# Two of four split-half entries hold the first raw pieces of the output projection during the value stage

## What was changed

In the value stage gate halves from the fifth on use entries 0 and 1 of the split ring in turn. Entries 2 and 3 of `w_high` and of `w_low` (8 KB a partition each, together) become the landing space of pieces 0 and 1 of the output projection; both loads stand at kt = 4 in the order, behind a wait for the fourth gate half. A half is split for the turn two earlier than before: turn kt splits gate half kt + 2 up to turn 7 and kt + 1 from turn 9. The last turn splits half 0 of the output projection; halves 1 to 3 are split between that turn and the gate copy and y products. The loads behind them in the order move up by two pieces.

```diff
+RING_SLOTS = 2
...
+def ring_entry(n):
+
+    few = HALVES * W_GATE + SPLITS <= n < HALVES * W_OUT0
+    return n % (SPLITS // 2 if few else SPLITS)
...
+        if kt == 4:
+            order += [(late.pop(0), SLOTS + LATE_SLOTS + LAST_SLOTS + n) for n in range(RING_SLOTS)]
         if kt >= 4 and kt % 2 == 0:
             order.append((late.pop(0), SLOTS + kt // 2 - 2))
...
+ENTRY = [ring_entry(n) for n in range(HALVES * W_END)]
+USED_BEFORE = [max([m + 1 for m in range(n) if ENTRY[m] == ENTRY[n]], default=0) for n in range(HALVES * W_END)]
+IN_RING = (HALVES * W_OUT0 + 2, HALVES * W_OUT0 + 3)
...
 def split_in(kt):
 
-    return SPLITS + kt if kt < GATE_TRANSPOSED + 2 else SPLITS + kt - 1 if kt > GATE_TRANSPOSED + 2 else None
+    return None if kt < 2 else kt + 2 if kt < GATE_TRANSPOSED + 2 else kt + 1 if kt > GATE_TRANSPOSED + 2 else None
...
+        with ExitStack() as first_pieces:
+            sb("high_entries", [P, SPLITS // 2, PART], F32, first_pieces)
+            in_high = sb("in_high", [P, PIECE], F32, first_pieces)
+            sb("low_entries", [P, SPLITS // 2, PART], F32, first_pieces)
+            in_low = sb("in_low", [P, PIECE], F32, first_pieces)
...
+                elif late >= LATE_SLOTS + LAST_SLOTS:
+                    sp.wait_ge(w_used, HALVES * W_GATE + SPLITS)
...
-                wait(act, w_used, n - SPLITS + 1)
-                nc.scalar.copy(wh[:, n % SPLITS, :], raw_part(w, i)).then_inc(w_hi, 1)
+                wait(act, w_used, USED_BEFORE[n])
+                if n in IN_RING:
+                    act.wait_ge(w_lo, n - 1)
+                nc.scalar.copy(wh[:, ENTRY[n], :], raw_part(w, i)).then_inc(w_hi, 1)
...
+            for i in range(1, SPLITS):
+                w_high(HALVES * W_OUT0 + i)
             for c in range(len(CHUNKS)):
                 y_high(c)
...
+            for i in range(1, SPLITS):
+                w_low(HALVES * W_OUT0 + i)
             gate_copy(1)
             for c in range(len(CHUNKS)):
                 y_of(c)
...
-                    if w > W_OUT0 or i >= SPLITS - 1:
+                    if w > W_OUT0 or i >= SPLITS:
```

More of the change, by code:

```diff
@@ L190, in trunk @@
         ring = sb("ring", [P, SLOTS, PIECE])
-        wh = sb("w_high", [P, SPLITS, PART], F32R)
-        wl = sb("w_low", [P, SPLITS, PART], F32R)
+        with ExitStack() as splitting:
+            wh = sb("w_high", [P, SPLITS, PART], F32R, splitting)
+            wl = sb("w_low", [P, SPLITS, PART], F32R, splitting)
+        with ExitStack() as first_pieces:
[3 more added lines that the diff above has]
+            in_low = sb("in_low", [P, PIECE], F32, first_pieces)
+            in_ring = (in_high, in_low)
+        sb("halves", [P, 2 * SPLITS * PART])
         with ExitStack() as layer0:
@@ L258, in trunk @@
         ps = ctx.enter_context(nc.psum_tensor("ps", [P, 8, 512], F32))
-        landed = [sem(f"landed{i}") for i in range(SLOTS + LATE_SLOTS + LAST_SLOTS)]
+        landed = [sem(f"landed{i}") for i in range(SLOTS + LATE_SLOTS + LAST_SLOTS + RING_SLOTS)]
         params_landed, mask_landed = sem("params_landed"), sem("mask_landed")
@@ L306, in slot @@
                 return late_ring[:, i - SLOTS, :]
-            return (last_a, last_u)[i - SLOTS - LATE_SLOTS][:, :]
+            if i < SLOTS + LATE_SLOTS + LAST_SLOTS:
+                return (last_a, last_u)[i - SLOTS - LATE_SLOTS][:, :]
+            return in_ring[i - SLOTS - LATE_SLOTS - LAST_SLOTS][:, :]
         def wait_landed(engine, what):
@@ L313, in low_part @@
         def low_part(engine, n, w, i):
-            return engine.tensor_tensor(wl[:, n % SPLITS, :], raw_part(w, i), wh[:, n % SPLITS, :].bitcast(F32), ALU.subtract)
+            return engine.tensor_tensor(wl[:, ENTRY[n], :], raw_part(w, i), wh[:, ENTRY[n], :].bitcast(F32), ALU.subtract)
         def raw_part(w, i):
@@ L1002, in wide @@
                     last = nc.tensor.matmul(ps[0:Q, bank, :], (xs_low if product == 1 else xs_high)[:, kt, :],
-                                            (wl if product == 2 else wh)[:, n % SPLITS, columns],
+                                            (wl if product == 2 else wh)[:, ENTRY[n], columns],
                                             start=kt == 0 and product == 0, stop=kt == KT - 1 and product == 2)
@@ L1015, in wide_end @@
                     columns = slice(WIDE * k, WIDE * (k + 1))
-                    last = three(ps[0:OWN, bank, :], high, low, wh[:, n % SPLITS, columns], wl[:, n % SPLITS, columns],
+                    last = three(ps[0:OWN, bank, :], high, low, wh[:, ENTRY[n], columns], wl[:, ENTRY[n], columns],
                                  i == HALVES - END_HALVES and k == 0, i == HALVES - 1 and k == PART_KT - 1)
@@ L1026, in wide_own @@
                     for part in (wh, wl):
-                        last = nc.tensor.matmul(ps[0:2 * OWN, bank, :], xs[:, kt, :], part[:, n % SPLITS, WIDE * k:WIDE * (k + 1)],
+                        last = nc.tensor.matmul(ps[0:2 * OWN, bank, :], xs[:, kt, :], part[:, ENTRY[n], WIDE * k:WIDE * (k + 1)],
                                                 start=kt == 0 and part is wh, stop=kt == PART_KT * end - 1 and part is wl)
```

## The program it belongs to

```python
def stick_breaking_mixer(xn, w_in, w_out):
    q, k, v, gate = jnp.split(xn @ w_in, 4, axis=-1)          # 512 x 2048 each, 16 heads of 128
    ...
    z = einsum('bqhd,bkhd->bhqk', q, k) * scale
    a = where(strict, exp(log_beta + between), 0.0)           # stick-breaking weights
    o = einsum('bhqk,bkhd->bqhd', a, v)
    return (o * silu(gate)) @ w_out
def short_conv_mixer(xn, w_in, conv_w, conv_b, w_out):
    b_gate, c_gate, u, gate = jnp.split(xn @ w_in, 4, axis=-1)
    y = depthwise_conv(c_gate * u, conv_w) + conv_b           # 3 taps
    return (b_gate * y * silu(gate)) @ w_out
# layer 0: x = x + stick_breaking_mixer(rmsnorm(x)); layer 1: x = x + short_conv_mixer(rmsnorm(x))
```

## Where the time went without the edit

| what | before |
|---|---|
| median of 3 runs | 641.84 us (641.57 to 641.85) |
| the profiled execution's own time | 642.24 us |
| its span on the slowest core (639.2 to 640.5 on the eight) | 640.5 us |
| TensorE busy | 618.6 us, 97% |
| VectorE busy | 339.7 us, 53% |
| ScalarE busy | 293.8 us, 46% |
| chain that ended last | PE 83%, DVE 9%, DMA 4%, ACT 3% |
| read from memory | 177.48 MB |

### Its profile

How to read it: one execution, slowest core, us unless ns; L and a number is a source line. 1 busy time by engine, 2 the same in 40 slices (tenths; PEclk the granted TensorE clock), 3 DMA queues, 4 the chain that set the end, 5 groups by cost and what they waited for, 6 DMA issues and landing times.

```text
span 640.5 us, 10130 instructions; the slowest of 8 cores (639.2 to 640.5 us)
## 1 busy us (share of the span) xinstructions
PE 618.6 (97%) x4370; PEld 548.4 (86%) x4370; DVE 339.7 (53%) x449; ACT 293.8 (46%) x356; POOL 1.2 (0%) x9
## 2 busy tenths in 40 slices
PE   6999999999999999999999999999999999999787
PEld 5555999999999999999999855689999999999553
DVE  4787433356454352222222289972655554654997
ACT  4665325545338162222222277853444443344584
POOL 0000000000000000000000000000000000000000
PEclk8999999999999999999999999999999999999799
DMA  8999999669419833888579999999999999999970
GB/s 243 335 346 336 322 313 323 193 175 297 186 39 317 304 135 133 260 262 265 188 243 306 292 331 342 337 345 338 336 328 346 339 336 343 333 337 340 344 256 16
DMA packets 30735, 178.65 MB, mean 279 GB/s; under 512 B 3228, under 2 KB 7452, under 8 KB 10268
## 3 DMA queue, kind: packets, MB, share of 16 engines
q1 hardware_dynamic: 30320, 177.29, 83.9%
q10 hardware_dynamic: 372, 0.73, 0.4%
HBM read 177.48 MB, written 0.52 MB: 278 GB/s over the span
## 4 chain that ended last, share of the span: by engine, by line
PE 83%; DVE 9%; DMA 4%; ACT 3%; issue 1%; SPq 1%; DVEq 0%; ACTq 0%
PE ps L1210 18%; PE ps L1002 15%; PE ps L1170 10%; PE ps L1108 10%; PE ps L1027 10%; PE ps L1089 9%; PE ps L1185 8%; DVE w_low L314 6%; DMA ring<-w_wide 4%; PE ps L1136 2%; PE ps L1124 1%; ACT w_high L435 1%; PE ps L1034 1%; ACT softplus_sb L482 0%; DVE z_masked L717 0%
## 5 line engine op out<-in xcount | busy, mean ns | idle before, releaser
L314 DVE TENSOR_TENSOR w_low<-ring,w_high 128x1024 fp32r<-128x1024 f32 x102 | 121.3, 1221 | 100.7 <-ACT w_high L435 100.7
L435 ACT CAST w_high<-ring 128x1024 fp32r<-128x1024 f32 x102 | 103.2, 1046 | 103.8 <-PE ps L1002 51.6
L314 DVE TENSOR_TENSOR w_low<-late_ring,w_high 128x1024 fp32r<-128x1024 f32 x60 | 71.2, 1219 | 45.2 <-ACT w_high L435 45.0
L435 ACT CAST w_high<-late_ring 128x1024 fp32r<-128x1024 f32 x60 | 61.0, 1047 | 50.1 <-PE ps L1027 33.6
L1108 PE MATMUL ps<-qp,x_halves 128*128 128x288 f32 (+2 forms) x528 | 78.3, 297 | 0.0
L1185 PEld LDWEIGHTS ps<-u,ring 128*128 128x128 f32 x512 | 68.6, 191 | 3.0
L1108 PEld LDWEIGHTS ps<-qp,x_halves 128*128 128x128 f32 x528 | 69.1, 190 | 0.1
L1185 PE MATMUL ps<-u,ring 128*128 128x72 f32 x512 | 66.9, 266 | 0.0
L1170 PE MATMUL ps<-a,x_split 128*128 128x288 f32 x480 | 66.4, 295 | 0.0
L1170 PEld LDWEIGHTS ps<-a,x_split 128*128 128x128 f32 x480 | 65.5, 188 | 0.8
L706 DVE SCALAR_TENSOR_TENSOR qp<-ps,prm,qp 128x360 fp32r<-128x360 f32 (+1 forms) x48 | 29.6, 618 | 63.8 <-ACT qp L462 63.7
(11 more groups left out here) (132 smaller groups left out, 682.8 us busy)
## 6 DMA issues: line engine op xcount, KB each, us to landing
ring<-w_wide SPq DMA_DIRECT2D x51, 1024.0 KB, 19.2
late_ring<-w_wide SPq DMA_DIRECT2D x29, 1024.0 KB, 20.4
ring<-w_k SPq DMA_DIRECT2D x16, 1024.0 KB, 14.7
ring<-w_v SPq DMA_DIRECT2D x16, 1024.0 KB, 9.3
late_ring<-w_n SPq DMA_DIRECT2D x16, 1024.0 KB, 19.7
ring<-w_n SPq DMA_DIRECT2D x13, 1024.0 KB, 18.5
ring<-w_g SPq DMA_DIRECT2D x8, 1024.0 KB, 8.0
last_a<-w_wide SPq DMA_DIRECT2D x5, 1024.0 KB, 22.4
```

What stands on the lines that cost most here:

```text
L314: return engine.tensor_tensor(wl[:, n % SPLITS, :], raw_part(w, i), wh[:, n % SPLITS, :].bitcast(F32), ALU.subtract)
L435: nc.scalar.copy(wh[:, n % SPLITS, :], raw_part(w, i)).then_inc(w_hi, 1)
```

## A guess before measuring

TensorE, working without gaps in the value stage, was taken as the bound, every added wait lengthening the kernel: 641.8 + 5 (value piece wait) + 2.8 (y products) = 649.6, plus about 1 for slow stretches: 650.5 us, range 646 to 655.

## Timing with the edit

Run time went up by 2.5%.

| | before | changed |
|---|---|---|
| time, median | 641.85 us (641.57 to 642.85) | 658.82 us (657.37 to 659.32) |
| ratio | | 1.0253, 95% interval 1.024 to 1.0266 |
| spans of the eight cores | 639.2 to 640.5 us | 650.2 to 657.6 us |
| value stage, first to last `weighted_x` product | 129.6 us on each core | 136.2 to 143.2 us |
| from there to the first y product | 9.5 to 9.6 us | 12.7 us |

The change makes the kernel slower, by 17 us. The loss is in the value stage and at the start of the output projection; the 226 us behind them kept their length. In a few executions the cores of one die ran at a lower clock and the time was more than 40 us longer; all ratios, and the times given for e4 and e5, leave these out.

The account below looks back on a forecast made before the run.

Parts of the forecast that it names:

- Value piece 9 is issued only after a gate half's split, and TensorE waits about 5 us: Value stage: piece 9 issued at 313.2 us, shortest landing 6.0 us, products due at 314.6, so TensorE waits 4.6, about 5.
- A slow stretch of TensorE behind the new idle times, up to 3 us each, adds about 1 us on average: Behind the new idle times: matmuls of 0.63 us instead of 0.39, up to 3 us each, about 1 on average.
- The y products start 3.3 us later, and 2.8 us of it stay lost: Output projection start: three splits push y products from 367.39 to about 370.7; one more ready half leaves 2.8 us lost.
- The early loads bring little: Two raw pieces loaded earlier: no TensorE wait behind 420 us ends in a transfer, so 2 MB head start shortens nothing.
- One number for all cores: Whole kernel: a single forecast time of 650.5 us, range 646 to 655, with no term for spread between cores.

Follow-up runs that it names:

- e4: Kernel before, with only the sync queue waiting for two more halves' split before reusing the slots of gate pieces 4 and 5: 658.71 us against 643.36, ratio 1.024.
- e5: Changed kernel with identity matmuls filling the waits, 6 ahead of value products 8 and 22 ahead of 9: 654.26 and 654.79 us against 642.63 for the kernel before.

## Review

### Why the prediction missed

The change took the kernel from 641.85 to 658.82 us where 650.5 (646 to 655) was forecast. The main cause is the late return of raw gate pieces: their slots take value pieces 7 and 9, so value piece 9 was issued at least 25 us later than before (29 on the slowest core), and value piece 8, which stands behind piece 7 in the order, some 17 us later. TensorE waited 3.2 to 6.4 us by core for pieces 8 and 9 and then ran at half its clock for a while, which cost another 2.7 to 8.1 us. With the value pieces put into other slots, all else of the change kept, the kernel took 647.79 us and the value stage its old 129.6 us; with nothing but a late return of two gate pieces put into the old kernel it took 658.71 us (643.36 for the old kernel beside both). What is left, about 4 us, comes from the splits of the output projection that now stand ahead of the y products: with these alone moved in the old kernel it took 647.54 us.

On the slowest core the 18.0 us of added span divide as follows, in the terms of the forecast: waits for value pieces 5.5 (forecast 5), the splits ahead of the y products 2.6 net (forecast 2.8), the lower clock 9.5 (forecast 1), and 0.4 before the value stage.

- **Value piece 9 is issued only after a gate half's split, and TensorE waits about 5 us.** Right. The wait was 4.19 us on the slowest core and 3.2 to 5.3 us on the others.
- **No other value piece was named.** Missed. Value piece 7 also took the slot of a late gate piece. It was issued at 287.8 us and landed in time, but a gate piece, a piece of the output projection and value piece 8 had queued up behind it, and piece 8, issued at 290.9 (273.8 before), landed 16 us later. On four of the eight cores that was a wait of 0.8 to 1.3 us. The page "DMA: Bandwidth & Descriptors" of the Trainium skill (Issuing engines are not separate DMA queues) says that DMAs, whichever engine starts them, run on the same 16 DMA engines and interleave. The trace agrees as far as one issuing engine can show it: of four 1 MB loads issued within 3.5 us the first landed after 7.2 us and the last after 16.2, where one issued behind an idle queue took 6.2.
- **A slow stretch of TensorE behind the new idle times, up to 3 us each, adds about 1 us on average.** This is the step that failed. The mechanism was named and its size was off: on the slowest core the clock cost 8.1 us in the value stage (3.25 + 4.0 at half speed and 0.8 in partly slow windows), more than the waits there, and 1.4 us more in the output projection. Over the eight cores it cost 4.7 us on average in the value stage, as much as the waits. The slow stretch came behind the wait for piece 9 on every core, and on the slowest core behind the 1.3 us wait too. With matmuls of the identity put into the waits the clock stayed at 1.00 and the kernel took 654.26 and 654.79 us (642.63 for the kernel before beside it), though the pieces came no earlier. The page "TensorE: Matmul & The Clock Gate" of the Trainium skill (HAM oscillation — how this bites in real kernels) tells of a kernel in which TensorE waits 3 to 5 us for each transfer and starts the next stretch slow. The trace agrees for the wait of 4.19 us, with a granted clock of 0.50 behind it; the wait of 1.31 us is shorter than the waits that the Trainium skill tells of there, and 0.50 followed it as well.
- **The y products start 3.3 us later, and 2.8 us of it stay lost.** Right for the splits: the y products started 3.1 us later on all cores, and the one more ready half took away a wait of 0.5 us. What came on top belongs to the clock: behind the 2.90 us of new idle time the first y products took 0.63 us each for 3.5 us, and the loss of this part grew to 4.0 us, on two cores to 4.8.
- **The early loads bring little.** Right. With them and with timely value pieces the ratio to the kernel before was 1.0074, without them and with the same late y products 1.0072.
- **One number for all cores.** The forecast had no term for the spread between cores, and the time is that of the slowest. The eight spans went up by 13.5 us on average (639.8 to 653.3), and the slowest of them by 17.1 (640.5 to 657.6), because the waits and the slow stretches fell unevenly. Even the average core lost more than the 8.7 us forecast.

### What to carry to other kernels

Where loads are issued in one order, a buffer that is given back later holds up every load behind it, not only the one that takes its place: follow each slot to its next user and compare the new release with the time at which that user is needed. A wait put into a stage where TensorE was never idle is to be priced with the slow stretch behind it; here that stretch cost about as much as the wait on the average core and more than the wait on the slowest. Filling the waits with idle matmuls, with nothing else changed, gave back about 5 us of 17. Putting the loads into slots that come free in time gave back the whole loss of the value stage. Two loads moved ahead brought nothing measurable here, where no later wait of TensorE ended in a transfer.

### What the runs showed of the hardware

- The granted clock fell to 0.50 behind an idle time of 1.31 us on one core of the changed kernel (and stayed there for some 6.5 us), while on cores 0, 2 and 4 waits of 0.76 to 1.05 us in the same place were followed by matmuls at full speed. The length of the wait alone does not decide it: with the late return alone in the old kernel, a wait of 1.62 us in that place was followed by a granted clock of 1.00 from 309 to 318 us on core 4 and of 0.62 on core 3.
- Matmuls of the identity that left at most 1.0 us idle in the wait for value piece 9 kept the clock at 1.00 on four cores; where 2.5 to 2.9 us were left it fell on three of four.
- A full TensorE is no proof of full speed: from 309 to 315.5 us it was busy for 6.50 of 6.50 us, with 29 matmul records, or 4.5 per us, against about 8 per us at the granted clock of 1.00.
- The fourth of four 1 MB loads issued in a burst landed 16.2 us after its issue, one issued first behind an idle queue 6.2 us after.
